# Narrow expert chunks: the up rows are transposed unfolded, and ScalarE and VectorE share the adding, the gating and the rounding

## The chip, the cores and the metric

One core of one Trainium2 chip runs the whole program. The metric is device time in microseconds (us), the median of several executions. The core has five engines that run their own instruction lists and meet at semaphores: TensorE (PE, matmuls; its weight loads are listed as PEld), VectorE (DVE), ScalarE (ACT), GpSimd (POOL) and SyncE (SP), which here issues the weight transfers.

## The reference

A two-layer model for 256 tokens of width 1024: attention and a dense feed-forward block, then a gated delta-rule block and a mixture of 8 experts. The change is in the experts.

```python
def swiglu(h, w_gate, w_up, w_down):
    return (jax.nn.silu(h @ w_gate) * (h @ w_up)) @ w_down

def moe_swiglu(h, w_router, w_gate, w_up, w_down):
    ...
    top_logits, top_idx = lax.top_k(logits, TOP_K)
    ...
    for e in range(N_EXPERTS):
        y = swiglu(ht, w_gate[e], w_up[e], w_down[e])
        out = out + combine[:, e:e + 1].astype(ht.dtype) * y
```

All values are float32. D_FF is 3584, TOP_K is 2.

## The kernel before

**Precision.** Matmuls run on a rounded type (fp32r). Each float32 operand is split in a high part (ScalarE copies it to fp32r) and a low part (VectorE subtracts the high part from the original), and products high*high, high*low and low*high are added up in PSUM.

**Work of the expert stage.** Each expert's weights come in 7 chunks of 512 hidden columns; one chunk is six blocks of 1 MB ("subs"): two of gate, two of up, two of down. For each block in turn SP issues the load into one of 6 raw slots (`w_raw`), ACT makes the high part (`ring_high`, line 397), DVE the low part (`ring_low`, line 402), and PE uses both. High and low parts live in a ring of 4 buffers, so `ring_high` of block n waits until PE has used block n-4. A raw slot is free again when its low part is made. All orders are written out by hand, once for each engine.

**Wide and narrow chunks.** A wide chunk serves up to 128 token slots and takes three matmuls per weight piece: 24 each for gate, up and down, of 512 columns each. A narrow chunk serves up to 64 slots: the high and low halves of its activations stand side by side as the 128 stationary columns, so two matmuls per piece are enough (16 each for gate, up and down), and the result has the high half's product in rows 0 to 63 and the low half's in rows 64 to 127, still to be added. That sum is done by `folded`: four float32 matmuls against the matrix `eye`, 64 columns wide, which has a 1 in row r of column r mod 64. They turn the rows and add the halves at once. For the gate they write PSUM bank 7 (`folded(0, mg)`), for the up rows bank 4 (`folded(1, ma)`). Then ACT takes SiLU of the gate (`narrow_silu`, tile `n_gate`), and DVE's `narrow_act` multiplies it with the up values from PSUM (tile `n_act`), rounds the product into the high half of `naHL` (`n_act_split`) and subtracts to get the low half. PE's `down_narrow` waits for that (`m_low_done`).

**Steps.** A step overlaps one chunk's gate and up with the chunk before's down. The subs of a step are numbered n0+6 to n0+11 on ACT and DVE: 6 and 7 are up, 8 and 9 down, 10 and 11 the gate of the chunk after. The stage runs 7 wide chunks of one expert, then three pairs of experts in which a wide and a narrow chunk alternate (`to_narrow`, `to_wide`), then 7 narrow chunks of the last expert (`narrow_step`), whose last down matmuls are `last_down`. The narrow activation is made in `to_wide` (20 times), in `narrow_step` (7 times) and once behind them.

Of the kernel before, what the change touches and what calls it, by code (L numbers as in the profile page):

```python
# [18 lines left out]
NC = F // CH  # L19
E = 8  # L20
# [70 lines left out]
def hybrid_kernel(nc, x, a_w_qkv, a_b_qkv, a_sinks, a_w_o, f_w_gate, f_w_up, f_w_down,  # L91
# [13 lines left out]
    with ExitStack() as ctx:  # L105
# [5 lines left out]
        def sem(name):  # L111
            if name not in sems:
                sems[name] = ctx.enter_context(nc.semaphore(name))
            return sems[name]
# [692 lines left out]
        def _(act):  # L807
# [439 lines left out]
            def experts(n0):  # L1247
                act.dma_start(w_fin[:], bcast(final_norm)).then_inc(sem("gains_in"), 16)

                def rows_high(t):  # L1250
                    act.wait_ge(xs_done, TT * rows_no["moe"] + t + 1)
                    nc.scalar.activation(xsH[:, t], xs[:, t], ACT.Copy).then_inc(sem("xsH_done"), 1)
# [65 lines left out]

                def y_out(n, q):
                    act.wait_ge(w_used, n0 + 4 + q * RAW)  # L1320
                    act.wait_ge(sem("y_stored"), 16 * Y_CLEAR + 16 * n)
                    nc.scalar.activation(ys[:].rearrange("p (b n) -> p b n", b=2), PS[:, 2:4, :], ACT.Copy).then_inc(sem("ys_out"), 1)
# [51 lines left out]
                def to_wide(q, par, k, y_of=None, narrow_x_of=None, half_of=None):  # L1374
                    ring_high(act, n0 + 6, q, par)
                    if y_of is not None:
                        y_out(y_of, q)
                    ring_high(act, n0 + 7, q, par)
                    narrow_silu(k)
                    ring_high(act, n0 + 8, q, par)  # L1380
                    if narrow_x_of is not None:
                        narrow_high(narrow_x_of)
                    silu(n0 + 6, q)
                    ring_high(act, n0 + 9, q, par)
                    if half_of is not None:
                        wide_high(half_of, 0)
                    ring_high(act, n0 + 10, q, par)
                    ring_high(act, n0 + 11, q, par)

                def narrow_step(q, par, k, y_of=None, narrow_y=False):  # L1390
                    ring_high(act, n0 + 6, q, par)
                    if y_of is not None:
                        y_out(y_of, q)
                    if narrow_y:
                        narrow_y_low(q)
                    ring_high(act, n0 + 7, q, par)
                    narrow_silu(k)
                    ring_high(act, n0 + 8, q, par)
                    narrow_gate_out(q)
                    ring_high(act, n0 + 9, q, par)  # L1400
                    ring_high(act, n0 + 10, q, par)
                    narrow_up_out(q)
                    ring_high(act, n0 + 11, q, par)
# [29 lines left out]
                narrow_silu(k0 + NC - 1)  # L1433
                act.wait_ge(sem("jobs_done"), 2)
# [35 lines left out]
        def _(pe):  # L1470
# [677 lines left out]
            def experts(n0):  # L2148
# [119 lines left out]
                def folded(i, src):  # L2268
                    for f in range(4):
                        col = NARROW * (4 * i + f)  # L2270
                        last = nc.tensor.matmul(PS[:, (7, 4)[i], col:col + NARROW], src[:, 128 * f:128 * f + 128], eye, start=True, stop=True)  # L2271
                    return last
# [67 lines left out]
                def to_narrow(q, par, first=False, final=False, x_wait=None, out_of=None, half_of=None, last_x=False):  # L2340
# [17 lines left out]
                    folded(0, mg).then_inc(sem("fold_ps"), 1)  # L2358
# [4 lines left out]
                def to_wide(q, par, first=False, final=False, x_wait=None, narrow_out_of=None, half_of=None, narrow_x_of=None):  # L2363
# [5 lines left out]
                    folded(1, ma).then_inc(sem("m_turn_ps"), 1)  # L2369
# [12 lines left out]
                def narrow_step(q, par, first=False, final=False, x_wait=False, narrow_out_of=None):  # L2382
# [5 lines left out]
                    folded(1, ma).then_inc(sem("m_turn_ps"), 1)  # L2388
# [3 lines left out]
                    folded(0, mg).then_inc(sem("fold_ps"), 1)  # L2392
# [33 lines left out]
                folded(1, ma).then_inc(sem("m_turn_ps"), 1)  # L2426
# [35 lines left out]
        def _(dve):  # L2462
# [559 lines left out]
            def experts(n0):  # L3022
# [7 lines left out]
                def rows_low(t):  # L3030
                    dve.wait_ge(sem("xsH_done"), t + 1)
                    V.tensor_tensor(xsL[:, t], xs[:, t], xsH[:, t].bitcast(f32), ALU.subtract).then_inc(sem("xsL_done"), 1)

                def all_gate_low(t):
                    dve.wait_ge(sem("first_out_high"), t + 1)
                    c = slice(CH * t, CH * t + CH)
                    V.tensor_tensor(ysL[:, c], PS[:, 2 + t, :], ysH[:, c].bitcast(f32), ALU.subtract).then_inc(sem("first_out_low"), 1)
# [51 lines left out]
                for b in range(2):  # L3089
                    dve.wait_ge(sem("first_out_high"), b + 3)  # L3090
# [36 lines left out]
                def narrow_act(q, k):  # L3127
                    dve.wait_ge(sem("m_high_done"), q + 1)
                    dve.wait_ge(sem("m_turn_ps"), q + 1)
                    V.tensor_tensor(na[:], PS[:, 4, 4 * NARROW:8 * NARROW].rearrange("p (f q) -> p f q", f=4), ng[:], ALU.mult)\  # L3130
                        .then_inc(sem("na_done"), 1)
                    dve.wait_ge(sem("na_done"), 2 * k + 1)
                    V.tensor_copy(naHL[:, :, 0:NARROW], na[:]).then_inc(sem("na_done"), 1)
                    dve.wait_ge(sem("na_done"), 2 * k + 2)
# [99 lines left out]
                def to_wide(q, par, k, narrow_x_of=None, half_of=None):  # L3234
# [6 lines left out]
                    ring_low(dve, n0 + 9, q, par)  # L3241
                    gated(q + 1, n0 + 8, q)
# [5 lines left out]
                def narrow_step(q, par, k, narrow_y_of=None):  # L3248
# [6 lines left out]
                    ring_low(dve, n0 + 9, q, par)  # L3255
                    ring_low(dve, n0 + 10, q, par)
# [33 lines left out]
                narrow_act(E * NC - 1, k0 + NC - 1)  # L3290
                pick_turned(0, pickZ, 0)
# [91 lines left out]
```

## Time and profile before

| | |
|---|---|
| median of 3 runs | 1451.35 us (1449.78 to 1451.54) |
| profiled execution, its own time | 1450.19 us |
| its span, first to last instruction | 1448.5 us |
| PE busy | 1409.9 us, 97% |
| DVE busy | 1193.8 us, 82% |
| ACT busy | 974.0 us, 67% |
| POOL busy | 161.2 us, 11% |
| mean granted TensorE clock | 0.995 of full |
| HBM read | 437.63 MB |

The profiled execution is 1.16 us below the median. The busy share of PE is the union of matmuls that overlap in its pipeline, so 97% doesn't say that it always had work to start. The expert stage begins at about 580 us of the span. The wide and narrow pairs run from about 700 to 1310 us, the last expert's narrow chunks from there to about 1436 us.

### The profile page before, as it was taken

How to read it: one execution, taken by the hardware profiler on the slowest of the kernel's cores; microseconds unless marked ns; L12 is line 12 of the kernel's file. 1: busy time of each engine (PE TensorE's matmuls, PEld its weight loads, DVE VectorE, ACT ScalarE, POOL GpSimd, SP SyncE). 2: the span in 40 equal slices, each digit the busy share in tenths (PEclk: the TensorE clock that was granted, in tenths of full speed). 3: DMA queues.
4: the chain of work that ended last, by engine and by line, in shares of the span. 5: the costliest groups of instructions: out<-in, count | busy, mean ns of one | idle time of the engine just before them, and what ended most of it. 6: DMA issues, size and time to landing. Idle time of an engine off the chain costs nothing.

```text
span 1448.5 us, 21105 instructions
## 1 busy us (share of the span) xinstructions
PE 1409.9 (97%) x7930; PEld 1172.9 (81%) x7930; DVE 1193.8 (82%) x994; ACT 974.0 (67%) x826; POOL 161.2 (11%) x178
## 2 busy tenths in 40 slices
PE   9999999999999999999999999999999999999896
PEld 7788888888998888888888887788887788887675
DVE  7765555555987467888999998999999999999998
ACT  6544434345645535777878878888878888879785
POOL 1002000002233214860000000000000000000100
PEclk9999999999999999999999999999999999999999
DMA  9339855555431134999999999999999999999994
GB/s 367 119 117 373 325 181 192 185 176 174 146 118 60 47 125 165 384 415 388 419 418 419 413 417 391 426 425 408 419 414 373 426 425 417 414 416 413 425 427 184
DMA packets 91190, 454.36 MB, mean 314 GB/s; under 512 B 8048, under 2 KB 8560, under 8 KB 48112
## 3 DMA queue, kind: packets, MB, share of 16 engines
q1 hardware_dynamic: 84272, 431.11, 75.0%
q0 software_dynamic: 5696, 20.45, 3.6%
q10 hardware_dynamic: 1152, 1.83, 0.4%
q8 instruction: 48, 0.79, 0.2%
q14 instruction: 22, 0.18, 0.0%
HBM read 437.63 MB, written 15.73 MB: 313 GB/s over the span
## 4 chain that ended last, share of the span: by engine, by line
PE 81%; DVE 10%; DMA 4%; ACT 2%; issue 2%; POOL 1%; SPq 0%; DVEq 0%; ACTq 0%; POOLq 0%
PE PS L410 20%; PE PS L412 19%; PE PS L411 19%; DVE w_low L402 6%; PE PS L2264 4%; PE PS L2265 4%; DMA w_raw<-in_m_w_blocks 3%; PE PS L1837 2%; PE PS L2282 2%; PE PS L2283 2%; PE PS L2271 2%; ACT w_high L397 1%; DVE w_low_moe L402 1%; DMA w_raw<-in_a_w_qkv 1%; PE PS L1565 1%
## 5 line engine op out<-in xcount | busy, mean ns | idle before, releaser
L402 DVE TENSOR_TENSOR w_low<-w_raw,w_high 128x2048 fp32r<-128x2048 f32 x252 | 569.1, 2285 | 16.6 <-ACT w_high L397 14.5
L397 ACT ACTIVATE w_high<-w_raw 128x2048 fp32r<-128x2048 f32 x252 | 477.8, 1916 | 54.2 <-PE PS L412 35.6
L410 PE MATMUL PS<-w_high,x_high 128*128 128x512 f32 x704 | 281.5, 400 | 2.5 <-DVE x_low L2728 1.1
L412 PE MATMUL PS<-w_high,x_low 128*128 128x512 f32 x704 | 275.6, 392 | 0.0
L411 PE MATMUL PS<-w_low,x_high 128*128 128x512 f32 x704 | 274.9, 390 | 0.0
L380 DVE TENSOR_TENSOR w_low<-w_raw,w_high 128x2048 fp32r<-128x2048 f32 x69 | 158.9, 2305 | 88.1 <-ACT w_high L376 88.0
L376 ACT ACTIVATE w_high<-w_raw 128x2048 fp32r<-128x2048 f32 x69 | 132.4, 1918 | 120.1 <-PE PS L412 116.0
L402 DVE TENSOR_TENSOR w_low_moe<-w_raw,w_high_moe 128x2048 fp32r<-128x2048 f32 x84 | 192.1, 2287 | 1.1 <-ACT w_high_moe L397 0.9
L397 ACT ACTIVATE w_high_moe<-w_raw 128x2048 fp32r<-128x2048 f32 x84 | 161.7, 1925 | 21.5 <-PE PS L412 16.6
L410 PEld LDWEIGHTS PS<-w_high,x_high 128*128 128x128 f32 x704 | 132.6, 188 | 31.1 <-DVE x_low L2728 1.3
L412 PEld LDWEIGHTS PS<-w_high,x_low 128*128 128x128 f32 x704 | 132.5, 188 | 29.3
L411 PEld LDWEIGHTS PS<-w_low,x_high 128*128 128x128 f32 x704 | 132.8, 189 | 26.5
L2264 PE MATMUL PS<-w_high,x_high 128*128 128x512 f32 x336 | 137.4, 409 | 8.3 <-DVE w_low L402 8.3
L2265 PE MATMUL PS<-w_low,x_high 128*128 128x512 f32 x336 | 132.3, 394 | 0.0
L2264 PEld LDWEIGHTS PS<-w_high,x_high 128*128 128x128 f32 x336 | 63.6, 189 | 30.2 <-DVE w_low L402 14.8
L2282 PE MATMUL PS<-w_high,n_act_split 128*128 128x512 f32 x204 | 81.8, 401 | 0.0
L2283 PE MATMUL PS<-w_low,n_act_split 128*128 128x512 f32 x204 | 80.8, 396 | 0.0
L2265 PEld LDWEIGHTS PS<-w_low,x_high 128*128 128x128 f32 x336 | 63.8, 190 | 12.0
L1303 ACT ACTIVATE m_act_high<-PS 128x512 fp32r<-128x512 f32 x28 | 16.8, 598 | 66.2 <-PE PS L2207 66.2
L410 PE MATMUL PS<-x_high,w_high 128*128 128x256 f32 x192 | 56.4, 294 | 0.0
L411 PE MATMUL PS<-x_low,w_high 128*128 128x256 f32 x192 | 54.3, 283 | 0.0
L412 PE MATMUL PS<-x_high,w_low 128*128 128x256 f32 x192 | 54.3, 283 | 0.0
(416 smaller groups left out, 2295.3 us busy)
## 6 DMA issues: line engine op xcount, KB each, us to landing
w_raw<-in_m_w_blocks SPq DMA_DIRECT2D x336, 1024.0 KB, 7.8
w_raw<-in_b_w_in SPq DMA_DIRECT2D x16, 1024.0 KB, 5.1
w_raw<-in_f_w_gate SPq DMA_DIRECT2D x14, 1024.0 KB, 5.2
w_raw<-in_f_w_up SPq DMA_DIRECT2D x14, 1024.0 KB, 5.0
w_raw<-in_f_w_down SPq DMA_DIRECT2D x14, 1024.0 KB, 4.9
x_slots_dram<-zeros POOLq DMA_DIRECT2D x12, 512.0 KB, 11.5
w_raw<-in_a_w_qkv SPq DMA_DIRECT2D x5, 1024.0 KB, 14.4
w_raw<-in_a_w_o SPq DMA_DIRECT2D x4, 1024.0 KB, 15.9
```

The source lines that it names most:

```text
L376: nc.scalar.activation(WH[:, n % SPLIT, :], W[:, n % RAW, :], ACT.Copy).then_inc(hi_done, 1)
L380: nc.vector.tensor_tensor(WL[:, n % SPLIT, :], W[:, n % RAW, :], WH[:, n % SPLIT, :].bitcast(f32), ALU.subtract).then_inc(lo_done, 1)
L397: nc.scalar.activation(ring(n, par)[0], W[:, n % RAW, :], ACT.Copy).then_inc(hi_done, 1)
L402: nc.vector.tensor_tensor(low, W[:, n % RAW, :], high.bitcast(f32), ALU.subtract).then_inc(lo_done, 1)
L410: nc.tensor.matmul(o, sH, mH, start=first, stop=False)
L411: nc.tensor.matmul(o, sH, mL, start=False, stop=False)
L412: return nc.tensor.matmul(o, sL, mH, start=False, stop=last)
L1837: last = nc.tensor.matmul(PS[halves(s), INV + s, HALF * hh:HALF * hh + HALF], lhs(s, hh), rhs(s, hh), start=True, stop=True)
L2264: nc.tensor.matmul(PS[:, bank, :], split[:, k, :], wh[:, kk], start=(k == 0), stop=False)
L2265: last = nc.tensor.matmul(PS[:, bank, :], split[:, k, :], wl[:, kk], start=False, stop=(k == KD - 1))
L2282: nc.tensor.matmul(o, naHL[:, f, :], wh[:, ff, cols_b], start=first and f == 0, stop=False)
L2283: last = nc.tensor.matmul(o, naHL[:, f, :], wl[:, ff, cols_b], start=False, stop=last_chunk and f == 3)
```

## The change

PE no longer folds the up rows of a narrow chunk: it transposes them whole with the routine that wide chunks use (`turned`: four transposes against the identity, 128 columns each), so bank 4 holds the high half and the low half side by side. ACT copies the low half to `na` (`narrow_rows_low`). DVE adds the high half from PSUM, then multiplies with the SiLU of the gate, both in `na`. ACT, not DVE, rounds the product into `naHL` (`narrow_high_act`), and DVE makes the low half (`narrow_low_act`), now behind the next `ring_low`. The gate rows are folded as before. Two semaphores of the start of the stage are made one, with the same waits.

```diff
+                def narrow_rows_low(q):
+                    act.wait_ge(sem("m_turn_ps"), q + 1)
+                    nc.scalar.activation(na[:], PS[:, 4, :].rearrange("p (f q) -> p f q", f=4)[:, :, NARROW:2 * NARROW], ACT.Copy)\
+                        .then_inc(sem("na_high"), 1)
+
+                def narrow_high_act(k):
+                    act.wait_ge(sem("na_done"), 2 * k + 2)
+                    nc.scalar.activation(naHL[:, :, 0:NARROW], na[:], ACT.Copy).then_inc(sem("na_high"), 1)
...
                     ring_high(act, n0 + 8, q, par)
+                    narrow_rows_low(q)
                     if narrow_x_of is not None:
                         narrow_high(narrow_x_of)
                     silu(n0 + 6, q)
                     ring_high(act, n0 + 9, q, par)
+                    narrow_high_act(k)
...
                     pe.wait_ge(sem("m_act_done"), q + 1)
-                    folded(1, ma).then_inc(sem("m_turn_ps"), 1)
+                    turned()
...
                 def narrow_act(q, k):
                     dve.wait_ge(sem("m_high_done"), q + 1)
-                    dve.wait_ge(sem("m_turn_ps"), q + 1)
-                    V.tensor_tensor(na[:], PS[:, 4, 4 * NARROW:8 * NARROW].rearrange("p (f q) -> p f q", f=4), ng[:], ALU.mult)\
-                        .then_inc(sem("na_done"), 1)
+                    dve.wait_ge(sem("na_high"), 2 * k + 1)
+                    up = PS[:, 4, :].rearrange("p (f q) -> p f q", f=4)
+                    V.tensor_tensor(na[:], up[:, :, 0:NARROW], na[:], ALU.add).then_inc(sem("na_done"), 1)
                     dve.wait_ge(sem("na_done"), 2 * k + 1)
-                    V.tensor_copy(naHL[:, :, 0:NARROW], na[:]).then_inc(sem("na_done"), 1)
-                    dve.wait_ge(sem("na_done"), 2 * k + 2)
+                    V.tensor_tensor(na[:], na[:], ng[:], ALU.mult).then_inc(sem("na_done"), 1)
+
+                def narrow_low_act(k):
+                    dve.wait_ge(sem("na_high"), 2 * k + 2)
                     V.tensor_tensor(naHL[:, :, NARROW:2 * NARROW], na[:], naHL[:, :, 0:NARROW].bitcast(f32), ALU.subtract)\
                         .then_inc(sem("m_low_done"), 1)
...
                     ring_low(dve, n0 + 9, q, par)
+                    narrow_low_act(k)
                     gated(q + 1, n0 + 8, q)
```

The same lines are added in `narrow_step` (there `narrow_gate_out` stands where `silu` stands here) and behind the last step.

The order of ACT's instructions in a `to_wide` step of the pairs' loop, before (from the SiLU of the narrow gate over blocks 8, 9, 10 to 11; `m_gate` is the SiLU of the wide gate):

```order
L1316 ACTIVATE n_gate<-PS 128x256
L396 REGISTER_ALU
L397 ACTIVATE w_high<-w_raw 128x2048
L1298 REGISTER_ALU
L1299 ACTIVATE m_gate<-PS 128x512
L397 ACTIVATE w_high<-w_raw 128x2048
L396 REGISTER_ALU
L397 ACTIVATE w_high<-w_raw 128x2048
L396 REGISTER_ALU
L397 ACTIVATE w_high_moe<-w_raw 128x2048
```

and the same place now:

```order
L1316 ACTIVATE n_gate<-PS 128x256
L396 REGISTER_ALU
L397 ACTIVATE w_high<-w_raw 128x2048
L1320 REGISTER_ALU
L1321 ACTIVATE n_act<-PS 128x256
L1298 REGISTER_ALU
L1299 ACTIVATE m_gate<-PS 128x512
L397 ACTIVATE w_high<-w_raw 128x2048
L1325 REGISTER_ALU
L1326 ACTIVATE n_act_split<-n_act 128x4x64
L396 REGISTER_ALU
L397 ACTIVATE w_high<-w_raw 128x2048
```

One copy of 256 elements stands ahead of the wide SiLU, and one behind block 9, ahead of block 10.

DVE in the same step, before (from the low part of block 8 to the gating of the next wide chunk, line 3196):

```order
L402 TENSOR_TENSOR w_low<-w_raw,w_high 128x2048
L3128 REGISTER_ALU
L3130 TENSOR_TENSOR n_act<-PS,n_gate 128x256
L3132 REGISTER_ALU
L3133 CAST n_act_split<-n_act 128x4x64
L3134 REGISTER_ALU
L3135 TENSOR_TENSOR n_act_split<-n_act,n_act_split 128x4x64
L400 REGISTER_ALU
L402 TENSOR_TENSOR w_low<-w_raw,w_high 128x2048
L3195 REGISTER_ALU
L3196 TENSOR_TENSOR m_act<-PS,m_gate 128x512
```

and the same place now:

```order
L402 TENSOR_TENSOR w_low<-w_raw,w_high 128x2048
L3142 REGISTER_ALU
L3143 REGISTER_ALU
L3145 TENSOR_TENSOR n_act<-PS,n_act 128x256
L3147 TENSOR_TENSOR n_act<-n_act,n_gate 128x256
L400 REGISTER_ALU
L402 TENSOR_TENSOR w_low<-w_raw,w_high 128x2048
L3150 REGISTER_ALU
L3151 TENSOR_TENSOR n_act_split<-n_act,n_act_split 128x4x64
L3211 REGISTER_ALU
L3212 TENSOR_TENSOR m_act<-PS,m_gate 128x512
```

The subtraction that PE waits for has moved behind the low part of block 9, and the rounding (CAST) has left DVE.

## Rows read from the trace of the kernel before

**Rows 1.** Stretches of the pairs and of the last expert: busy us, PEclk, DMA share, GB/s

```profile
700.00:1310.00 610.00, 603.63 (x2804) 491.07 (x2804) 579.25 (x346) 494.66 (x347) 3.81 (x7) 1.00 1.00 414
1330.00:1424.00 94.00, 84.37 (x389) 66.55 (x387) 91.19 (x74) 76.99 (x55) 6.20 (x5) 0.96 1.01 426
```

**Rows 2.** Waits from 700 to 1310 us: total, times, longest

```profile
DVE m_act L3196 <- PE PS L412: 23.5, 20, 1.3
ACT w_high L397 <- DMA w_raw<-in_m_w_blocks: 1.3, 3, 0.6
```

**Rows 3.** PE's timeline over one pair: start, us, instruction

```profile
1205.98 1.00 PE L2271 MATMUL PS<-cst,m_act 128*128 128x64 f32 x8
...
1207.10 0.39 PE L411 MATMUL PS<-w_low,x_high 128*128 128x512 f32 x1
...
1212.40 0.40 PE L2282 MATMUL PS<-w_high,n_act_split 128*128 128x512 f32 x1
...
1219.78 0.60 PE L2207 MATMUL PS<-cst,m_act 128*128 128x128 f32 x4
...
1220.45 0.39 PE L2265 MATMUL PS<-w_low,x_high 128*128 128x512 f32 x1
...
1225.20 0.50 PE L410 MATMUL PS<-w_high,m_act_high 128*128 128x512 f32 x1
...
1236.32 0.89 PE L2271 MATMUL PS<-cst,m_act 128*128 128x64 f32 x7
```

**Rows 4.** ACT's timeline over the same pair

```profile
1206.17 0.60 ACT L1299 ACTIVATE m_gate<-PS 128x512 f32<-128x512 f32 x1 [0.80 <-PE PS L412]
1206.67 1.91 ACT L397 ACTIVATE w_high<-w_raw 128x2048 fp32r<-128x2048 f32 x1
1209.83 1.92 ACT L397 ACTIVATE w_high<-w_raw 128x2048 fp32r<-128x2048 f32 x1 [1.26 <-PE PS L412]
...
1220.42 0.60 ACT L1303 ACTIVATE m_act_high<-PS 128x512 fp32r<-128x512 f32 x1 [2.23 <-PE PS L2207]
1220.91 1.91 ACT L397 ACTIVATE w_high<-w_raw 128x2048 fp32r<-128x2048 f32 x1
```

**Rows 5.** DVE's timeline over the same pair

```profile
1208.02 0.42 DVE L3130 TENSOR_TENSOR n_act<-PS,n_gate 128x256 f32<-128x256 f32 x1
...
1209.14 2.28 DVE L402 TENSOR_TENSOR w_low<-w_raw,w_high 128x2048 fp32r<-128x2048 f32 x1
1212.69 0.69 DVE L3196 TENSOR_TENSOR m_act<-PS,m_gate 128x512 f32<-128x512 f32 x1 [1.26 <-PE PS L412]
...
1222.85 2.29 DVE L402 TENSOR_TENSOR w_low<-w_raw,w_high 128x2048 fp32r<-128x2048 f32 x1
```

**Rows 6.** ACT, 500 to 1450 us, groups by form: busy us, mean ns

```profile
L1316 ACT ACTIVATE n_gate<-PS 128x256 f32<-128x256 f32 x28 | 10.3, 369 | 0.0
```

**Rows 7.** DVE's timeline around one narrow chunk of the last expert

```profile
1379.55 0.41 DVE L3130 TENSOR_TENSOR n_act<-PS,n_gate 128x256 f32<-128x256 f32 x1
1380.00 0.29 DVE L3133 CAST n_act_split<-n_act 128x256 fp32r<-128x256 f32 x1
1380.33 0.42 DVE L3135 TENSOR_TENSOR n_act_split<-n_act,n_act_split 128x256 fp32r<-128x256 f32 x1
1380.67 2.29 DVE L402 TENSOR_TENSOR w_low_moe<-w_raw,w_high_moe 128x2048 fp32r<-128x2048 f32 x1
1382.87 6.69 DVE L402 TENSOR_TENSOR w_low<-w_raw,w_high 128x2048 fp32r<-128x2048 f32 x3
```

**Rows 8.** PE's timeline around the same chunk

```profile
1380.88 1.10 PE L2271 MATMUL PS<-cst,m_gate 128*128 128x64 f32 x8 [1.49 <-DVE n_act_split L3135]
1381.79 0.48 PE L2282 MATMUL PS<-w_high,n_act_split 128*128 128x512 f32 x1
```

**Rows 9.** The end: DVE's next to last activation, PE's last down matmuls

```profile
1423.56 0.42 DVE L3130 TENSOR_TENSOR n_act<-PS,n_gate 128x256 f32<-128x256 f32 x1
...
1432.54 0.50 PE L2230 MATMUL PS<-w_high,n_act_split 128*128 128x512 f32 x1 [1.83 <-DVE n_act_split L3135]
```

More of the change, by code:

```diff
@@ L1251, in rows_high @@
                     act.wait_ge(xs_done, TT * rows_no["moe"] + t + 1)
-                    nc.scalar.activation(xsH[:, t], xs[:, t], ACT.Copy).then_inc(sem("xsH_done"), 1)
+                    nc.scalar.activation(xsH[:, t], xs[:, t], ACT.Copy).then_inc(sem("first_out_high"), 1)
                 def all_gate_high(t):
@@ L1398, in narrow_step @@
                     ring_high(act, n0 + 8, q, par)
+                    narrow_rows_low(q)
                     narrow_gate_out(q)
                     ring_high(act, n0 + 9, q, par)
+                    narrow_high_act(k)
                     ring_high(act, n0 + 10, q, par)
@@ L1433, in experts @@
                 narrow_silu(k0 + NC - 1)
+                narrow_rows_low(E * NC - 1)
+                narrow_high_act(k0 + NC - 1)
                 act.wait_ge(sem("jobs_done"), 2)
@@ L2266, in gate_up_narrow, with gate_folded @@
                         last.then_inc(w_used, 1)
-                def folded(i, src):
+                def gate_folded():
                     for f in range(4):
-                        col = NARROW * (4 * i + f)
-                        last = nc.tensor.matmul(PS[:, (7, 4)[i], col:col + NARROW], src[:, 128 * f:128 * f + 128], eye, start=True, stop=True)
-                    return last
+                        last = nc.tensor.matmul(PS[:, 7, NARROW * f:NARROW * f + NARROW], mg[:, 128 * f:128 * f + 128], eye, start=True, stop=True)
+                    last.then_inc(sem("fold_ps"), 1)
                 def down_narrow(n, r, par, first, last_chunk):
@@ L2357, in to_narrow @@
                         pe.wait_ge(sem("x_half_low"), LAST_X)
-                    folded(0, mg).then_inc(sem("fold_ps"), 1)
+                    gate_folded()
                     if out_of is not None:
@@ L2387, in narrow_step @@
                     pe.wait_ge(sem("m_act_done"), q + 1)
-                    folded(1, ma).then_inc(sem("m_turn_ps"), 1)
+                    turned()
                     gate_up_narrow(n0 + 6, q, par, 1, xz_split)
@@ L2391, in narrow_step @@
                     pe.wait_ge(sem("m_silu_done"), q + 2)
-                    folded(0, mg).then_inc(sem("fold_ps"), 1)
+                    gate_folded()
                     if narrow_out_of is not None:
@@ L2425, in experts @@
                 pe.wait_ge(sem("m_act_done"), E * NC)
-                folded(1, ma).then_inc(sem("m_turn_ps"), 1)
+                turned()
                 pe.wait_ge(sem("jobs_done"), 2)
@@ L3030, in rows_low @@
                 def rows_low(t):
-                    dve.wait_ge(sem("xsH_done"), t + 1)
+                    dve.wait_ge(sem("first_out_high"), 2 * t + 1)
                     V.tensor_tensor(xsL[:, t], xs[:, t], xsH[:, t].bitcast(f32), ALU.subtract).then_inc(sem("xsL_done"), 1)
                 def all_gate_low(t):
-                    dve.wait_ge(sem("first_out_high"), t + 1)
+                    dve.wait_ge(sem("first_out_high"), 2 * t + 2)
                     c = slice(CH * t, CH * t + CH)
@@ L3089, in experts @@
                 for b in range(2):
-                    dve.wait_ge(sem("first_out_high"), b + 3)
+                    dve.wait_ge(sem("first_out_high"), b + 5)
                     V.tensor_tensor(xL[:, 4 * b:4 * b + 4, 0:128], PS[:, 6 + b, :].rearrange("p (k c) -> p k c", k=4),
@@ L3255, in narrow_step @@
                     ring_low(dve, n0 + 9, q, par)
+                    narrow_low_act(k)
                     ring_low(dve, n0 + 10, q, par)
@@ L3290, in experts @@
                 narrow_act(E * NC - 1, k0 + NC - 1)
+                narrow_low_act(k0 + NC - 1)
                 pick_turned(0, pickZ, 0)
```

## The prediction

> **What bounds the kernel now.** I read the stretches first, since the change touches two stages that may have different limits. From 700 to 1310 us (wide and narrow chunks in turn) PE is busy 603.63 of 610 us, DVE 579.25, and the DMA share is 1.00 at 414 GB/s. In the last expert (1330 to 1424 us) PE has only 84.37 of 94 us, DVE 91.19, and the weights come at 426 GB/s [rows 1]. Three resources are nearly full in each, so only waits can tell.
>
> In the pairs, ACT waits for a weight transfer 3 times, 1.3 us in all, while DVE waits 20 times, 23.5 us in all, for PE to end the wide up matmuls before it can gate them (line 3196) [rows 2]. So the loads are fast enough and DVE has some 1.2 us to spare once in a pair. PE's timeline gives the loop [rows 3]: the fold at 1205.98 comes back at 1236.32, so a pair takes 30.34 us. Follow it once round. Fold of the up rows (1205.98), wide up, narrow down (1212.40), narrow gate, transposes of the wide rows (1219.78). ACT then starts its copy at 1220.42, 0.04 after the transposes end, and at 1220.91 the high part of block 8 [rows 4]. That ends at 1222.82, and DVE starts the low part at 1222.85 [rows 5]. It ends at 1225.14, and PE starts the wide down at 1225.20 [rows 3]. Then come 48 matmuls of PE without a wait, and the fold again. The stretch from the fold to the narrow down is on this loop, so time saved there is saved in every pair, unless the narrow down now waits for something.
>
> In the last expert the activation starts at 1379.55 and, three chunks later, at 1423.56 [rows 7, 9]: 14.67 us for a chunk of six blocks, 2.44 us for a block of 1.05 MB, which is the rate of rows 1. There the loads set the pace. PE waits 1.49 us for DVE in each chunk [rows 8], so PE's time is worth nothing there.
>
> **The change part by part.**
>
> *PE.* From the start of the fold to the second matmul behind it: 1207.10 - 1205.98 = 1.12 us. The same with the four transposes: 1220.45 - 1219.78 = 0.67 us [rows 3]. The change swaps one for the other: 0.45 us less for each narrow chunk. The transposes overlap, 0.60 us for all four [rows 3]. The Trainium skill ("TensorE: Matmul & The Clock Gate", Part 4: PE-mode transpose) gives about 275 ns for one transpose in a kernel. Taken four times that is 1.1 us, and the swap would be worth nothing; this trace's span of four disagrees, and I go by it.
>
> *The new hand-over in a pair.* Counting from T, the start of the transposes (1205.98 in the old frame). The narrow down needs the low half of the activation. Now ACT must first copy the up rows: transposes end T+0.60, ACT starts T+0.64. The copy has no row of its own. The SiLU of 256 elements from PSUM takes 0.369 us [rows 6], and a following ACT instruction starts about 0.10 before its forerunner ends (1206.17 plus 0.60 against 1206.67 [rows 4]), so it costs 0.27. The wide SiLU costs 0.50, block 9's high part 1.91, the way to DVE 0.03 (1222.82 to 1222.85). Block 9's low part costs 2.20 (1380.67 to 1382.87) and the subtraction 0.42 [rows 7]. The low half is ready at T + 0.64 + 0.27 + 0.50 + 1.91 + 0.03 + 2.20 + 0.42 = T+5.97, and PE starts 0.06 later, at T+6.03. PE's own road: before, the narrow down started 6.42 after the fold (1212.40 - 1205.98); less 0.45 it is ready at T+5.97. So it waits 0.06, and a first matmul behind a wait is 0.11 longer (0.50 against 0.39 [rows 3]). The pair gets 0.45 - 0.17 = 0.28 us shorter.
>
> DVE's part is hidden: before, the activation starts at T+2.04 (1208.02) [rows 5]. Now add 0.45 and multiply 0.34 end at about T+2.9, ahead of block 9's high part at T+3.35. DVE's work then ends at T+5.9 while the wide rows come at about T+6.26, so the 1.26 us of idle time [rows 5] pay for the extra wait; without that cover it would cost some 0.6 us in a pair. ACT's rounding falls in the gap of 1.26 us ahead of block 10 [rows 4]. It is a copy from SBUF for which no row stands; it lies between 0.27 us and the 0.50 of the 512-wide SiLU. Queued behind it is block 10's high part, which ends at T+5.8 (1209.83 + 1.92 [rows 4]) and which DVE takes up only behind the wide gating, at T+6.7 (1212.69 [rows 5]). So: nothing.
>
> Of 20 `to_wide` steps two also turn in the next narrow inputs on ACT between the copy and the wide SiLU. There ACT is late anyway and I count no gain. Gain in the pairs: 18 x 0.28 = 5.0 us.
>
> *The last expert.* Here the order hurts. Count from N, the start of `narrow_act` on DVE. Before, the low half was ready at N+1.20 and PE went on at N+1.33 (1380.88 - 1379.55) [rows 7, 8]. Now: add 0.45, multiply 0.34, block 9's low part 2.20, subtraction 0.42, 0.13 to PE, together N+3.54, 2.2 us later. PE folds the gate, 0.91 (1380.88 to 1381.79 [rows 8]), then does the 8 matmuls of block 8 at 0.23 apiece (23 matmuls from 1207.10 to 1212.40 [rows 3]) with the longer first and the tail of the last, 2.1. At N+6.55 the ring buffer is free and ACT can make the next step's block 6 (four blocks on): 0.04 + 1.91 + 0.03, then DVE has the low parts 6, 7 and 8 to do, 6.60, and only then the next `narrow_act`: N+15.13. That is a new loop, 15.13 against the 14.67 that the loads allow: 0.46 us for each chunk that is paced by loads now, three of them: 1.4 us. The chunk with `y_narrow` between block 6 and 7 loses some 0.8 more, but the chunks behind it wait for loads queued earlier, so I take 0 and keep 0.8 as upper bound. PE's saved 0.45 is worth nothing here.
>
> *The end.* Before, PE started the last down matmuls 8.98 us after the next to last activation (1432.54 - 1423.56) [rows 9], having waited 1.83 for DVE. Now PE gets its low half at 3.54, then the gate fold 0.91, 16 matmuls 3.8 and two small ones about 0.2: 8.4. Transposes end 9.0, copy 0.41 (no neighbour to overlap), add 0.49, multiply 0.42, rounding 0.46 with its hop, subtraction 0.46, hop 0.05: 11.3. That is 2.3 us later. DVE's closing additions to h are queued behind the subtraction, so the end moves with it.
>
> **Sum.** -5.0 + 1.4 + 2.3 = -1.3 us. Against the profiled execution's own time, 1450.19 us, that is 1448.9. The median of the runs shown is 1.16 us above that execution, so the forecast for the median is 1451.35 - 1.3 = 1450.0 us. A measurement of this kernel can hardly tell 0.2%, 2.9 us, from no change, so this is no change.
>
> **Rivals.**
>
> *A, the above*, a gain in the pairs eaten by the last expert: 1450.0, its own range 1447.5 to 1452.5. Chance 0.50.
>
> *B, the hand-over in the pairs is in time*: the two roads differ by only 0.06 us, so it needs little, an ACT copy that overlaps more, for instance. Then 20 x 0.45 = 9.0 us are gained, and with 3.7 lost behind: -5.3, 1446.0. For it: the closeness. Against it: the longer first matmul comes with any wait. Chance 0.28.
>
> *C, slower, the loads are the limit in the pairs too.* For it: the DMA share is 1.00 there [rows 1], and 414 GB/s is not far below 426. Against it: ACT hardly waits for them [rows 2]. 12 blocks of 1.049 MB at 426 GB/s need 29.5 us, below the 30.06 that I forecast for a pair; the mechanism decides if the rate that can be had in the pairs is 414, because then nothing is gained: 3.7 to 4.5 us are lost, 1455.0 to 1455.9. Chance 0.12. The Trainium skill ("DMA: Bandwidth & Descriptors", Specifications) puts the ceiling of the SBUF side at 435 GB/s and HBM for one core at about 358. By 435 an estimated 28.9 us would do for a pair; by 358 it would need 35.1, which the 30.34 us measured here exclude.
>
> *D, slower, the hand-over is later than I count*: each 0.1 us more on the way ACT copy, SiLU, block 9, subtraction costs 18 x 0.1 = 1.8 us. From 0.23 us more (the copy and the SiLU without overlap, say) the total passes +2.9. At 0.3: -1.3 + 5.4 = +4.1, 1455.4. Chance 0.10.
>
> **How the numbers follow.** The time is A's. The range, 1446.0 to 1455.0, takes in B and the near edge of C; it leaves out most of C and D. Faster by over 0.2%: B's 0.25 and 0.05 of A, 0.30. Slower: C 0.10, D 0.07, A 0.03, 0.20. Within: 0.50.
>
> **What the profile after would show.** Right: in the pairs, transposes of `m_act` at 56 chunks and none of the 64-wide fold on it; a pair of about 30.06 us; DVE's wait at the wide gating down from 1.26 to some 0.4; a short wait of PE's narrow down for DVE's subtraction. In the last expert, intervals of about 15.1 us between the activations, ACT waiting for PE at block 6 where it waited for a transfer, PE waiting some 3.5 us instead of 1.5, and 11.3 us from the next to last activation to the last down matmuls. Wrong: a pair of 29.9 or less (B), a pair still at 30.3 with ACT waiting for transfers (C) or with a PE wait of 0.4 us and more at the narrow down (D), or a last expert that keeps 14.67.

## The result, and the profile after

The changed kernel is slower. Median 1454.26 us (1450.93 to 1458.87, 22 runs) against 1450.28 us (1448.35 to 1452.64, 22 runs) for the kernel before: ratio 1.0027, 95% interval 1.002 to 1.0033. I forecast 1450.0 us and a change of -1.3 us; it is about +3.9 us. The profiled execution has a span of 1451.4 us, 2.9 more than before.

First the stretches, in the form of [rows 1]:

```profile
700.00:1310.00 610.00, 601.79 (x2761) 486.06 (x2762) 588.07 (x350) 511.02 (x392) 3.80 (x7) 1.00 1.01 419
1330.00:1424.00 94.00, 80.12 (x342) 64.28 (x340) 85.27 (x70) 75.01 (x65) 6.33 (x5) 0.91 0.96 401
```

(The columns are the stretch, its length, the busy time of PE, PEld, DVE, ACT and POOL with the number of instructions, the granted clock of TensorE as a share of full, the DMA share and GB/s.) The pairs run faster and so move more bytes in the same time (419 GB/s for 414). In the last expert PE, DVE and ACT are less busy than before, the loads have fallen from 426 to 401 GB/s, and the granted clock of TensorE from 0.96 to 0.91. No engine is nearly full there any more, so it must be waits that set the pace.

To see where the time goes, I cut the span at four marks in DVE's timeline: the first and the last activation in a `to_wide` step, the last one in a `narrow_step`, and the final scaling (`y_tokens`).

| profiled execution | first to last activation of the pairs | last expert, 7 steps | closing part |
|---|---|---|---|
| before | 713.77 to 1299.06: 585.3 | to 1423.56: 124.5 | to 1443.19: 19.6 |
| changed | 712.97 to 1292.37: 579.4 | to 1422.60: 130.2 | to 1446.13: 23.5 |
| difference | -5.9 | +5.7 | +3.9 |
| forecast | -5.0 | +1.4 | +2.3 |

(These add up to +3.7. The first mark itself comes 0.8 us earlier, which makes the span's +2.9.)

**The pairs** went as worked out. PE over one pair, to be held against [rows 3] (start, us, instruction):

```profile
1206.30 0.49 PE L2296 MATMUL PS<-w_high,n_act_split 128*128 128x512 f32 x1
...
1219.13 0.50 PE L410 MATMUL PS<-w_high,m_act_high 128*128 128x512 f32 x1 [0.17 <-DVE w_low L402]
...
1230.24 0.60 PE L2222 MATMUL PS<-cst,m_act 128*128 128x128 f32 x4
...
1236.34 0.50 PE L2296 MATMUL PS<-w_high,n_act_split 128*128 128x512 f32 x1
```

The narrow downs start at 1206.30 and 1236.34: a pair takes 30.04 us (forecast 30.06, before 30.34). The narrow down starts 6.10 after the transposes (1236.34 - 1230.24; forecast 6.03) and has the long first matmul of one that waited. On ACT and DVE, as in [rows 4] and [rows 5]:

```profile
1230.88 0.38 ACT L1321 ACTIVATE n_act<-PS 128x256 f32<-128x256 f32 x1 [1.24 <-PE PS L2222]
1231.15 0.59 ACT L1299 ACTIVATE m_gate<-PS 128x512 f32<-128x512 f32 x1
1231.63 1.92 ACT L397 ACTIVATE w_high<-w_raw 128x2048 fp32r<-128x2048 f32 x1
1233.44 0.41 ACT L1326 ACTIVATE n_act_split<-n_act 128x256 fp32r<-128x256 f32 x1
```

```profile
1232.29 0.41 DVE L3145 TENSOR_TENSOR n_act<-PS,n_act 128x256 f32<-128x256 f32 x1
1232.74 0.43 DVE L3147 TENSOR_TENSOR n_act<-n_act,n_gate 128x256 f32<-128x256 f32 x1
1233.58 2.29 DVE L402 TENSOR_TENSOR w_low<-w_raw,w_high 128x2048 fp32r<-128x2048 f32 x1 [0.42 <-ACT w_high L397]
1235.79 0.42 DVE L3151 TENSOR_TENSOR n_act_split<-n_act,n_act_split 128x256 fp32r<-128x256 f32 x1
1236.51 0.69 DVE L3212 TENSOR_TENSOR m_act<-PS,m_gate 128x512 f32<-128x512 f32 x1 [0.30 <-PE PS L412]
```

The copy starts 0.64 after the transposes and costs 0.27, as assumed. DVE waits 0.42 for block 9's high part and 0.30 at the wide gating, which together take the place of the 1.26 in [rows 5].

**The last expert** is where the forecast broke. The steps, from one activation to the next, in us:

| | 1 | 2 | 3 | 4 | 5 | 6 | 7 |
|---|---|---|---|---|---|---|---|
| before | 30.94 | 15.47 | 17.83 | 16.25 | 14.66 | 14.75 | 14.60 |
| changed | 30.60 | 16.27 | 17.82 | 15.73 | 17.96 | 15.16 | 16.69 |

(The first holds the last wide chunk too.) The first four take 80.42 us together, before 80.49; the last three take 49.81, before 44.01. So in this profile the whole loss lies in the last three. I forecast 15.13 for each of them. The sixth has it (15.16), the fifth and the seventh are far longer. DVE, PE and ACT around the fifth and sixth, to be held against [rows 7] and [rows 8]:

```profile
1372.79 0.42 DVE L3145 TENSOR_TENSOR n_act<-PS,n_act 128x256 f32<-128x256 f32 x1
...
1375.79 0.42 DVE L3151 TENSOR_TENSOR n_act_split<-n_act,n_act_split 128x256 fp32r<-128x256 f32 x1
1376.12 4.48 DVE L402 TENSOR_TENSOR w_low<-w_raw,w_high 128x2048 fp32r<-128x2048 f32 x2
1383.74 2.29 DVE L402 TENSOR_TENSOR w_low<-w_raw,w_high 128x2048 fp32r<-128x2048 f32 x1 [3.13 <-ACT w_high L397]
```

```profile
1376.34 1.90 PE L2285 MATMUL PS<-cst,m_gate 128*128 128x64 f32 x8 [3.15 <-DVE n_act_split L3151]
1377.99 0.77 PE L2296 MATMUL PS<-w_high,n_act_split 128*128 128x512 f32 x1
1378.57 0.63 PE L2297 MATMUL PS<-w_low,n_act_split 128*128 128x512 f32 x1
1378.99 0.63 PE L2296 MATMUL PS<-w_high,n_act_split 128*128 128x512 f32 x1
...
1394.30 1.10 PE L2285 MATMUL PS<-cst,m_gate 128*128 128x64 f32 x8 [2.16 <-DVE n_act_split L3151]
1395.21 0.48 PE L2296 MATMUL PS<-w_high,n_act_split 128*128 128x512 f32 x1
```

```profile
1381.79 1.91 ACT L397 ACTIVATE w_high<-w_raw 128x2048 fp32r<-128x2048 f32 x1 [3.59 <-PE PS L2297]
...
1397.34 3.74 ACT L397 ACTIVATE w_high<-w_raw 128x2048 fp32r<-128x2048 f32 x2 [1.18 <-PE PS L2297]
```

The low half is ready 3.42 after the activation's start (1376.21 - 1372.79), PE goes on at 3.55 (forecast 3.54), having waited 3.15. But then the gate's fold takes 1.65 us to the first down matmul instead of 0.91, and the matmuls come every 0.43 us instead of every 0.23. ACT waits 3.59 for PE to free the ring buffer, and DVE 3.13 for ACT. The sixth step has the same loop with matmuls at full pace. ACT starts the next step's first block 6.59 us behind the activation there (1397.34 - 1390.75), where my sum had 6.55 + 0.04; in the fifth step it is 9.00 (1381.79 - 1372.79). The granted clock in stretches of 3 us shows why (columns as above):

```profile
1373.00:1376.00 3.00, 0.19 (x1) 0.00 (x0) 2.97 (x4) 2.41 (x4) 0.00 (x0) 1.00 1.01 429
1376.00:1379.00 3.00, 2.67 (x11) 2.48 (x12) 3.00 (x3) 2.20 (x2) 0.00 (x0) 0.57 1.01 426
1379.00:1382.00 3.00, 3.00 (x9) 2.32 (x8) 1.60 (x1) 0.21 (x1) 0.00 (x0) 0.50 1.01 426
...
1391.00:1394.00 3.00, 1.14 (x5) 0.57 (x4) 2.97 (x4) 2.47 (x4) 0.00 (x0) 1.00 1.02 404
1394.00:1397.00 3.00, 2.70 (x16) 2.40 (x17) 3.00 (x3) 2.17 (x2) 0.00 (x0) 1.00 1.02 412
```

In the fifth step PE does almost nothing for a whole stretch (0.19 of 3 us), and then has the lower of its two levels, 1.2 in place of 2.4 GHz. The Trainium skill ("TensorE: Matmul & The Clock Gate", Part 1: The HAM clock gate) says that a monitor sets the clock by how busy PE has been; the trace agrees here: full at 1394 to 1397, behind a stretch with 1.14 of 3 us busy, and 0.50 at 1379 to 1382, behind the one with 0.19. In the seventh step PE waits 2.56 us, and the clock is 0.67 from 1412 to 1415.

**The closing part.** The last down matmuls:

```profile
1435.48 0.50 PE L2245 MATMUL PS<-w_high,n_act_split 128*128 128x512 f32 x1 [2.37 <-DVE n_act_split L3151]
```

That is 12.88 after 1422.60 (the last step's activation), where [rows 9] have 8.98 and I forecast 11.3.

The 22 runs of the changed kernel fit this, though loosely: the run with the lowest mean clock (0.985) took 1458.87 us, the two with 0.988 took 1456.91 and 1458.14, the three with 0.992 took 1450.93 to 1451.64. The correlation of time and mean clock over all 22 is -0.74.

### The profile page after: what moved, and what is told of

Its sections match the earlier page's. It is cut to its first block, busy times and chain, and to the rows that moved or that the text cites. A ratio compares the mean times of both kernels' runs of the same rounds, so it can differ in the third digit from the quotient of the medians.

```text
span 1451.4 us, 20953 instructions
## 1 busy us (share of the span) xinstructions
PE 1402.1 (97%) x7818; PEld 1164.1 (80%) x7818; DVE 1197.2 (82%) x994; ACT 989.6 (68%) x882; POOL 161.0 (11%) x178
## 3 DMA queue, kind: packets, MB, share of 16 engines
HBM read 437.63 MB, written 15.73 MB: 312 GB/s over the span
## 4 chain that ended last, share of the span: by engine, by line
PE 78%; DVE 12%; ACT 4%; issue 3%; DMA 2%; POOL 1%; SPq 0%; DVEq 0%; ACTq 0%; POOLq 0%
PE PS L410 20%; PE PS L412 19%; PE PS L411 19%; DVE w_low L402 7%; ACT w_high L397 3%; PE PS L2296 3%; PE PS L2297 3%; PE PS L1852 2%; PE PS L2279 2%; PE PS L2280 2%; PE PS L2222 1%; DVE w_low_moe L402 1%; DMA w_raw<-in_a_w_qkv 1%; DMA w_raw<-in_m_w_blocks 1%; PE PS L1580 1%
## 5 line engine op out<-in xcount | busy, mean ns | idle before, releaser
L2296 PE MATMUL PS<-w_high,n_act_split 128*128 128x512 f32 x204 | 86.1, 422 | 0.0
L410 PE MATMUL PS<-w_high,m_act_high 128*128 128x512 f32 x128 | 52.4, 409 | 4.2 <-DVE w_low L402 3.9
```

The source lines that it names most:

```text
L410: nc.tensor.matmul(o, sH, mH, start=first, stop=False)
L2296: nc.tensor.matmul(o, naHL[:, f, :], wh[:, ff, cols_b], start=first and f == 0, stop=False)
```

## The experiments

Each profile is cut at the same marks as above:

| profiled execution | pairs | last expert | closing part | ratio of times, 95% interval |
|---|---|---|---|---|
| before | 585.3 | 124.5 | 19.6 | |
| changed | 579.4 | 130.2 | 23.5 | 1.0027, 1.002 to 1.0033 |
| e1: new form in the pairs only | 579.6 | 124.5 | 19.9 | 0.9984, 0.9973 to 0.9995 |
| e2: in the last expert only | 584.1 | 132.6 | 22.2 | 1.0073, 1.0057 to 1.0089 |
| e3: changed, early subtraction | 579.5 | 133.3 | 22.4 | 1.0034, 1.0021 to 1.0048 |
| e4: changed, idle matmuls | 579.6 | 127.1 | 22.0 | 1.0003, 0.9991 to 1.0015 |
| e5: before, late subtraction | 585.4 | 130.3 | 21.3 | 1.0059, 1.0041 to 1.0076 |
| e6: pairs, DVE rounds | 576.6 | 125.0 | 19.7 | 0.9958, 0.9947 to 0.9969 |
| e7: before, idle matmuls | 585.3 | 125.2 | 19.9 | 0.9999, 0.999 to 1.0007 |
| e8: e6 and idle matmuls | 576.8 | 124.4 | 19.6 | 0.9938, 0.9925 to 0.9951 |
| e9: e1 and idle matmuls | 579.1 | 124.7 | 19.6 | 0.996, 0.9946 to 0.9974 |
| e10: e6 again | 576.7 | 124.6 | 19.6 | 0.9964, 0.9952 to 0.9976 |
| e11: e8 again | 576.7 | 125.4 | 19.6 | 0.9958, 0.9945 to 0.9972 |
| e12: changed again | 581.5 | 130.5 | 23.5 | 1.0034, 1.0022 to 1.0047 |

What stands ahead of the pairs is the same code in all and scatters by some us between executions (the first mark lies at 711.3 to 719.0).

**Theory and rivals.** Theory: the late subtraction makes PE wait 3 us, which puts PE on the loop of the step, and the clock's fall behind that wait makes the loop longer still. Rivals: the loads take back what the pairs gain; the hand-over between ACT and DVE costs, not the order; the clock's fall only goes along with another wait.

### Where: e1 and e2

In e1 `narrow_step` and the closing activation are as before, in e2 `to_wide` is. For e1, in ACT's and in PE's `narrow_step` (DVE's goes alike; `up_folded` is the old fold of the up rows):

```diff
                     ring_high(act, n0 + 8, q, par)
-                    narrow_rows_low(q)
                     narrow_gate_out(q)
                     ring_high(act, n0 + 9, q, par)
-                    narrow_high_act(k)
...
                     pe.wait_ge(sem("m_act_done"), q + 1)
-                    turned()
+                    up_folded()
```

> The new form in the 20 to_wide steps of the pairs only; the last expert and the closing activation keep the fold, the rounding on DVE and the old order. Theory (the pairs gain what the sum said, the last expert loses by its new order): pairs of 30.05 us, the last expert's activations 14.67 us apart again, in all 6 to 7 us under the kernel before, ratio 0.9955. Rival (the loads pay the gain back: the transfers are nearly full in the pairs, so what is gained there is waited for in the last expert): the total within 2 us of the kernel before, ratio 0.999 to 1.000.

> The new form in the last expert's narrow steps and the closing activation only; the pairs keep the fold. Theory: pairs of 30.34 us, the last expert and the end lose what they lose in the changed kernel, 5.7 + 3.9 = 9.6 us, ratio 1.0065. If the rival holds (the loss in the last expert is only the gain of the pairs paid back to the loads), the loss is far smaller here, 3 us or less, ratio 1.002.

e1: 1448.26 against 1451.17 us, e2: 1461.99 against the same. By the marks the stages are independent: the pairs are short and the last expert is unharmed in e1, the other way round in e2, and the changes of e1 (-5.5 us over the three stages) and e2 (+9.4) come close to the changed kernel's +3.7 together. The medians don't add up so well: -2.9 and +10.8 make +7.9, and the changed kernel has +3.9. e1's profile refutes the loads as the creditor: the 5.7 us that its pairs gain arrive at the end of the last expert, 124.5 us later. e2 came as expected. But e1's total gain, 2.9 us, is half of what its stages say and of the 6 to 7 that I expected. In its profile 4.5 us are lost behind the last mark, where the stores of the result end 9.8 us after the start of `y_tokens` instead of 5.3. That is not bound to the kernel: one and the same kernel has 6.6 us there in e6 and 9.2 in e10 below. How often it happens in e1's other runs is not known, so it stays a possible cause of the missing 3 us. e9 below tries the clock as another.

### The order alone: e5

```diff
-                    narrow_act(q, k)
+                    narrow_act(q, k, late=True)
                     ring_low(dve, n0 + 9, q, par)
+                    narrow_low_act(k)
```

(`late=True` leaves the subtraction to `narrow_low_act`; multiplying and rounding stay where they were, on DVE.)

> The kernel before with one instruction moved: in the last expert's steps DVE makes the low part of block 9 ahead of the subtraction of the narrow activation, not behind it. Fold, rounding on DVE and everything else stay, so there is no hand-over to ACT. Theory (in the last expert it is the late subtraction alone that costs, by PE's longer wait, the loop through block 8's ring buffer and the fall of the TensorE clock): activations 15.1 us apart at full clock and 16 to 18 where it falls, PE waiting 3 us for DVE, in all 5 to 9 us over the kernel before, ratio 1.0035 to 1.006. Rival (the hand-over and ACT's two copies cost it): the kernel before within 1 us, ratio 1.000.

1459.73 against 1450.88 us, as expected. One subtraction moved behind one 2.2 us instruction in each step, nothing else, costs as much in the last expert as the whole change (130.3 for 130.2), with no hand-over to ACT. PE's rows of two of its steps:

```profile
1369.72 1.96 PE L2271 MATMUL PS<-cst,m_gate 128*128 128x64 f32 x8 [3.08 <-DVE n_act_split L3139]
...
1387.35 1.10 PE L2271 MATMUL PS<-cst,m_gate 128*128 128x64 f32 x8 [1.58 <-DVE n_act_split L3139]
```

Behind the wait of 3.08 the fold takes 1.96 (lower clock) and that step 17.63; behind the one of 1.58 it takes 1.10 and the step 15.01.

### The hand-over with the early order: e3

```diff
+                    narrow_high_act(k)
                     ring_high(act, n0 + 9, q, par)
-                    narrow_high_act(k)
...
+                    narrow_low_act(k)
                     ring_low(dve, n0 + 9, q, par)
-                    narrow_low_act(k)
```

> The changed kernel with one thing swapped in the last expert's steps: ACT's rounding stands ahead of the high part of block 9 and DVE's subtraction ahead of its low part, so transposes, copies and the hand-over stay and only the order is the old one. Theory (the order is the cause): low half some 1.8 us behind the start of the activation in place of 3.4, the step paced by the loads again (14.7 us), the TensorE clock as in the kernel before, in all about 5 us under the kernel before, ratio 0.9965. Rival (the hand-over between ACT and DVE, or the two added ACT copies, are the cost): the last expert stays above 15 us for a chunk and the total 1 to 3 us above the kernel before, ratio 1.001 to 1.002.

1456.36 against 1451.17 us: my expectation failed. The rival's steps of over 15 us came, and the total is still worse than its 1 to 3 us. DVE in one step:

```profile
1393.28 0.42 DVE L3145 TENSOR_TENSOR n_act<-PS,n_act 128x256 f32<-128x256 f32 x1
1393.73 0.43 DVE L3147 TENSOR_TENSOR n_act<-n_act,n_gate 128x256 f32<-128x256 f32 x1
1394.64 0.43 DVE L3151 TENSOR_TENSOR n_act_split<-n_act,n_act_split 128x256 fp32r<-128x256 f32 x1 [0.48 <-ACT n_act_split L1326]
1396.44 4.49 DVE L402 TENSOR_TENSOR w_low<-w_raw,w_high 128x2048 fp32r<-128x2048 f32 x2 [1.37 <-ACT w_high L397]
```

ACT rounds only when DVE has multiplied, and block 9's high part is queued behind the rounding. So DVE waits 0.48 for the one and 1.37 for the other: 3.16 us from the first row to the last plus six blocks of 2.20 make 16.36, and the last four steps take 16.37 to 16.38. The clock has no part in this: it falls behind the fifth and the sixth activation (0.58 at 1379 to 1382, 0.60 at 1396 to 1399) and is full behind the seventh (1.00 from 1410 to 1426), and all are equally long. So with ACT in the middle both orders tried here cost: late, PE waits; early, DVE waits. The stage has little room on DVE, which was busy 43.34 of 44.01 us over three steps before (1379.55 to 1423.56), 14.45 of 14.67 for each. Not tested is e6's form (below) in the last expert, with the rounding back on DVE and all early; it would add some 0.45 us to these 14.45, by estimate more than the 14.67.

### The clock: e4, e7 and e12

```diff
+                    if keep_busy:
+                        pe.wait_ge(sem("ys_out"), PAIRS + 1)
+                        for _ in range(8):
+                            nc.tensor.matmul(PS[:, 3, :], identR[:], xH[:, 0:4, 128:256], start=True, stop=True)
                     pe.wait_ge(sem("m_low_done"), q + 1)
```

> The changed kernel with 8 matmuls of 512 columns without use (into a PSUM bank that is free then) in five of the last expert's steps, just ahead of PE's wait for the low half; they take 1.8 us of a wait of 2.2 to 3.2 us. Theory (much of the loss comes because TensorE's granted clock falls to its lower level behind that wait, and the matmuls behind it are on the step's path): the granted clock stays at its full level in the last expert, its steps take 15.1 to 15.2 us in place of up to 18, in all 4 to 6 us less than the changed kernel, so 1 to 3 us under the kernel before, ratio 0.998 to 0.9995. Rival (the clock's fall is only a companion of a wait for something else): steps as long as before, total as the changed kernel, ratio 1.0027.

> The kernel before with the same 8 idle matmuls in five of the last expert's steps. It is the control for the run with them in the changed kernel. Theory (the clock matters only where PE's work is on the step's path; before, the loads set the step): no change, ratio 0.9995 to 1.0005, steps of 14.7 us. Rival (a higher clock helps the last expert whatever its order): 2 us or more faster, ratio 0.9985 or less.

> The changed kernel a second time. Theory (the TensorE clock falls behind PE's long waits in the last expert, not always at the same step): pairs of 30.05 us again; last expert's steps of 15.1 to 15.2 us where the clock is full and 16.5 to 18 where it falls, at other steps than in the first profile; ratio 1.002 to 1.0045. Rival (the long steps belong to fixed places, the loads or the stores of results there): the long steps at the same places.

e4: 1451.29 against 1451.17 us; its ratio of 1.0003 against the changed kernel's 1.0027 and 1.0034 is some 4 us gained by matmuls whose result nothing uses, and the intervals do not touch. I had expected 1 to 3 us under the kernel before; it is level with it. The clock in its profile:

```profile
1373.00:1376.00 3.00, 3.00 (x15) 2.49 (x14) 2.97 (x4) 2.41 (x3) 0.00 (x0) 1.00 1.01 426
1376.00:1379.00 3.00, 2.17 (x14) 1.67 (x13) 3.00 (x3) 3.00 (x3) 0.00 (x0) 1.00 1.01 423
```

and PE there (line 2407 is the idle work):

```profile
1375.00 1.98 PE L2407 MATMUL PS<-x_high,identR 128*128 128x512 f32 x8
1377.81 1.10 PE L2285 MATMUL PS<-cst,m_gate 128*128 128x64 f32 x8 [0.83 <-DVE n_act_split L3155]
```

Its last four steps take 15.24, 15.15, 15.15 and 15.20 us: the loop that I had priced at 15.13. The second step has no idle matmuls: there PE waits 3.03 us, the clock is 0.50 from 1328 to 1331, and the step takes 17.84 us, where the changed kernel took 16.27 with the clock at full. Its last down matmuls start 11.29 us after the last step's activation, forecast 11.3:

```profile
1431.06 0.50 PE L2245 MATMUL PS<-w_high,n_act_split 128*128 128x512 f32 x1 [2.37 <-DVE n_act_split L3155]
```

(1419.77 is the activation.) e7: 1450.18 against 1450.88 us, ratio 0.9999. The same idle work in the kernel before gives nothing. Without it the clock of that kernel falls too (in the sixth step, 0.61 from 1396 to 1399), but the step takes 14.75 us all the same: PE is not on its loop. So the clock costs where the late subtraction has put PE on the loop. e12: 1454.32 against 1449.66 us, and its steps 4 to 7 are 16.72, 16.49, 16.38 and 15.20: long where the first profile had 15.73 and 15.16. The fifth is long in both, the others are not bound to a place. One of them falls on a wait of 2.24 us, and behind it:

```profile
1394.00:1397.00 3.00, 1.78 (x12) 1.65 (x13) 3.00 (x3) 3.00 (x3) 0.00 (x0) 1.00 0.99 358
1397.00:1400.00 3.00, 3.00 (x9) 2.33 (x8) 2.49 (x2) 0.96 (x2) 0.00 (x0) 0.51 0.99 350
```

while the first profile kept its clock behind a wait of 2.16 (1394.30 above). But the length of the wait doesn't tell when it falls. The first profile also kept the clock behind waits of 3.04 us (second step) and 2.24 (fourth); it fell behind waits of 1.88 and 1.93 in e5, and behind this one of 1.43 in the kernel before:

```profile
1395.54 1.10 PE L2271 MATMUL PS<-cst,m_gate 128*128 128x64 f32 x8 [1.43 <-DVE n_act_split L3135]
```

```profile
1396.00:1399.00 3.00, 3.00 (x13) 2.41 (x13) 3.00 (x2) 3.00 (x3) 0.00 (x0) 0.61 1.00 423
```

### A version that beats both: e6, e8 to e11

In the pairs only, with the last expert as in the kernel before:

```diff
 def narrow_act(q, k):
                     V.tensor_tensor(na[:], up[:, :, 0:NARROW], na[:], ALU.add).then_inc(sem("na_done"), 1)
...
                     V.tensor_tensor(na[:], na[:], ng[:], ALU.mult).then_inc(sem("na_done"), 1)
+                    dve.wait_ge(sem("na_done"), 3 * k + 2)
+                    V.tensor_copy(naHL[:, :, 0:NARROW], na[:]).then_inc(sem("na_done"), 1)
+                    dve.wait_ge(sem("na_done"), 3 * k + 3)
+                    V.tensor_tensor(naHL[:, :, NARROW:2 * NARROW], na[:], naHL[:, :, 0:NARROW].bitcast(f32), ALU.subtract)\
+                        .then_inc(sem("m_low_done"), 1)
```

> New form in the pairs alone, and there DVE keeps the rounding: PE transposes, ACT copies the low rows, DVE adds, gates, rounds and subtracts, all ahead of the low part of block 9. The last expert is the old one. Theory (what is left of the pairs' hand-over costs 0.17 us a pair, since PE's narrow down waits for a subtraction that stands behind block 9): the low half is ready 2 us before PE wants it, pairs of 29.9 us, 18 x 0.17 = 3 us better than the kernel with the new form in the pairs only, 5 to 9 us under the kernel before, ratio 0.994 to 0.9965. Rival (DVE, with 0.45 us more in each pair, becomes the limit): pairs of 30.1 us or more.

> The kernel with the new form in the pairs and the rounding on DVE, plus the 8 idle matmuls in five of the last expert's steps. Theory: the last expert is paced by loads, so the clock kept up gives nothing: as without them, within 1 us, 5 to 9 us under the kernel before. Rival (the gain of the pairs is lost in part to a low clock in the last expert): 2 us or more faster than without them.

> The kernel with the new form in the pairs only, plus the 8 idle matmuls in five of the last expert's steps. That kernel without them was 2.9 us faster than before where its pairs gain some 6. Theory (the missing 3 us are a low TensorE clock in the last expert and behind it): 5 to 7 us under the kernel before, ratio 0.9955 to 0.9965. Rival (the pairs' gain is paid back elsewhere, the clock has no part): 3 us, ratio 0.998.

> The kernel with the new form in the pairs and the rounding on DVE, a second time, on the same chip as its partner with idle matmuls. Expected as the first time, ratio 0.9958 within 0.001, pairs of 29.87 us.

> The same with the 8 idle matmuls, a second time. If the 2.3 us between the two were real, 2 to 3 us faster than its partner again, ratio 0.994; if they were scatter, the same as its partner within 1 us.

e6: 1443.59 against 1450.88 us, and 1444.33 against 1449.66 the second time. ACT still copies the low rows; only the rounding is back on DVE and all four DVE instructions stand ahead of block 9:

```profile
1198.03 0.60 PE L2217 MATMUL PS<-cst,m_act 128*128 128x128 f32 x4
```

```profile
1200.08 0.41 DVE L3145 TENSOR_TENSOR n_act<-PS,n_act 128x256 f32<-128x256 f32 x1
1200.52 0.42 DVE L3147 TENSOR_TENSOR n_act<-n_act,n_gate 128x256 f32<-128x256 f32 x1
1200.98 0.29 DVE L3149 CAST n_act_split<-n_act 128x256 fp32r<-128x256 f32 x1
1201.31 0.42 DVE L3151 TENSOR_TENSOR n_act_split<-n_act,n_act_split 128x256 fp32r<-128x256 f32 x1
1204.27 0.69 DVE L3223 TENSOR_TENSOR m_act<-PS,m_gate 128x512 f32<-128x512 f32 x1 [0.33 <-PE PS L412]
```

The low half is there at 1201.73, 3.70 after the transposes' start (1198.03) instead of 5.97. A pair takes 29.87 us (before 30.34): PE has its 0.45 back in full, and DVE still waits 0.33. It pays for the extra 0.45 us on DVE with time it had.

Whether the idle matmuls add something to e6 stays open: e8 is 2.3 us under e6 (1441.30 for 1443.59; ratios 0.9938 and 0.9958), e11 1.8 us under e10 (1442.57 for 1444.33; 0.9958 and 0.9964). I had expected less than 1 us, then 2 to 3 if it was real; the intervals overlap both times. For e1 the same pair is 0.9984 (e1) and 0.996 (e9, 1445.08 against 1449.66 us, taken in another set of runs); the intervals touch only at 0.9973 to 0.9974. That speaks for the clock as the taker of e1's missing 3 us, in runs that are not profiled, but it isn't shown: e7 had no gain from the same work, e1's own profile has the ordinary length in the last expert, and the late stores are the other candidate.

## Why the prediction was wrong, point by point

- **PE saves 0.45 us a narrow chunk; the hand-over gives back 0.17.** Right. Pairs of 30.04 to 30.07 us against 30.06, and with the hand-over's cost taken away (e6) 29.87 against 29.9.
- **Gain in the pairs 5.0 us.** 5.9 in the profile, 3.8 in that of e12, 5.7 to 6.1 in those of e1, e3, e4 and e9. The steps with narrow inputs that I counted at nothing gained too: before 33.02 and 33.02 at these places, now 32.55 and 32.63.
- **DVE's and ACT's parts are hidden in the pairs.** Right, with 0.30 us of DVE's wait left.
- **The loads are no limit in the pairs.** Right (rival C false): 419 GB/s here, 421 in e6 between 700 and 1300 us.
- **A new loop of 15.13 us in the last expert.** The loop is real and so is its length, 15.15 in e4. The step that failed is its price for PE's share: "the 8 matmuls of block 8 at 0.23 apiece" and 0.91 for the fold, read from [rows 3, 8] at full clock. Behind waits that the change itself had made longer (3.15 us in the fifth step, 2.56 in the seventh), the granted clock fell to its lower level, and in the fifth the matmuls took 0.43 apiece and the fold 1.65. I had mechanism and place and left out what the longer wait does to the engine that waits: 17.96 and 16.69 us in place of 15.13, some 4.4 us in the profile.
- **Only three of the steps lose, 1.4 us.** Right in the changed kernel's profile as to the steps: the first four together are as long as before. The second, with `y_narrow`, takes 0.80 more (the bound that I had kept) and the fourth 0.52 less. In e4, where the clock stays full in the last three, they lose 1.5 us. Its whole last expert loses 2.6, more than 1.4 + 0.8: the second step, the one with the clock at 0.50, takes 2.4 more than before, and the fourth gives back only 1.0. "PE waits 1.49 us in each chunk" I had read off one row; the trace of before has such waits of 0.31 to 1.49 at five of the eight folds.
- **The end, 11.3 us to the last down matmuls.** 11.29 in e4, 12.88 in the changed kernel with matmuls at 0.43 just before it (1427.86 to 1429.99).
- **Sum.** The profile has the pairs 0.9 us better than forecast, the last expert 4.3 worse and the closing part 1.6 worse. With idle matmuls, e4's profile has -5.7 + 2.6 + 2.3 = -0.8 us at the marks, forecast -1.3. Its runs, 1.0003 (0.9991 to 1.0015), are level with the kernel before, so they can't tell whether a small gain is left when the clock is kept; that idle work takes off about as much as the change lost is what they show.
- **The range.** 1454.26 lies inside 1446.0 to 1455.0, but by luck: the upper end came from rival C, whose mechanism was false. For my own mechanism I had 1447.5 to 1452.5.
- **Rival B** was false, with a pair of 30.04 us and not 29.9. **Rival D** (slower, by a late hand-over) placed the cost in the pairs and was false; no rival of mine had a late hand-over cost more in the last expert.

## What to carry to other kernels

Moving one small instruction behind a longer one is priced by who waits for it, not by its length: 0.42 us of subtraction behind 2.2 us, seven times, cost 8.9 us in e5. Where a change lengthens a wait of PE, even in a stage where PE has time to spare, price the work behind that wait at the lower clock too, and see whether it then lies on the loop. And a change that pays in one stage needn't be made in the next: the same form gained in the pairs, where PE was the limit, and lost in the last expert, where it wasn't.

## What the runs showed of the hardware that I had not expected

- Four float32 transposes of 128 columns take 0.60 us in all and hold up the next matmul by 0.36 (before, 1219.78: it starts at 1220.14); four float32 matmuls of 64 columns are eight instructions and hold it up by 0.81 (1205.98, it starts at 1206.78).
- The granted clock fell behind a wait of PE of 1.43 us (before) as well as of 3.15 (changed), and stayed full behind one of 3.04 (changed): one wait's length doesn't tell. In the five steps of e4 with eight idle matmuls of 512 columns in the wait it stayed full (1.00 from 1350 to 1440).
- An ACT copy of 256 elements from SBUF to fp32r takes 0.41 us (1233.44), one from PSUM 0.38 (1230.88), SiLU from PSUM 0.369.
- From the start of `y_tokens` to the end of the span, when its four stores of 256 KB are done, twelve profiles have 5.3 to 6.6 us, and e1 and e10 have 9.8 and 9.2.
